# One encoder layer on eight cores: the first four chunks weight by weight, PSUM banks by least recent use, and a new order of requests

## The chip, the cores and the metric

The kernel runs on the 8 cores of one Trainium2 chip. Each core computes one of the eight batch elements; the cores exchange nothing, and they read the same weights from memory. The metric is the device time of the slowest core, in microseconds (us). TensorE is PE in the views, its weight load PEld, VectorE is DVE, ScalarE is ACT, GpSimd is POOL, and SyncE, which asks for most transfers, is SP.

## What is computed

```python
D_MODEL, SEQ, CHUNK = 1024, 4096, 128     # a batch element is 32 chunks of 128 rows
RET_HEADS, RET_DK, RET_DV, D_FF = 4, 128, 256, 2816

h = rmsnorm(x, g_pre_mix)
q, k, v, g, u, sv, a_ret, a_sgu = split(h @ w_in)
# retention: a forward and a backward scan over the chunks, each with its own decay per head
q, k = rotary(q), rotary(k) * 128 ** -0.5
o = retention(q, k, v, forward) + retention(q, k, v, backward, strict)
y_ret = (layernorm(o) * silu(g)) @ w_ret_o
# spatial gating: a 128 x 128 mixing of the rows of a chunk, in 4 groups of columns
z = layernorm(gelu(sv), sgu_ln_g, sgu_ln_b)
y_sgu = (gelu(u) * (w_spatial @ z + b_spatial)) @ w_sgu_o
x = x + rmsnorm((sigmoid(a_ret) * y_ret + sigmoid(a_sgu) * y_sgu) @ w_out, g_post_mix)
h2 = rmsnorm(x, g_pre_ffn)
hid = conv3(h2 @ w_up) + conv_b
a, b = split(hid)
x = x + rmsnorm((gelu(a) * b) @ w_down, g_post_ffn)
```

## The kernel before

Every engine has one program, written out by hand in the order in which it does its work; semaphores join them. An engine, and SP's list of transfers too, stands at the first wait that isn't met, and all behind it stands as well. There are three stages.

**First stage**, the backward pass over the 32 chunks (r = 0 to 31, the last rows of x first; some 365 us). Per chunk: SP loads 128 rows of x (`load_x`, six buffers); ScalarE squares and normalizes them (`square`, `normed`); TensorE transposes (`htrans`); VectorE copies the transpose to SBUF as hT (`ht`). TensorE makes the key product (8 matmuls of 512 columns, weights `wk_`), the value product in two column halves (16 matmuls, weights `wv_`), the state product of the chunk before (`kv_mm`, key B), and, LAG = 2 chunks behind, SV, the product for the gating branch (`sv`, 16 matmuls, weights in `wbuf` 0 and 1). VectorE multiplies the keys with the rotation (L1295 to L1298), POOL adds (L1554, L1555) and scales them (L1556). ScalarE copies values out of PSUM (L1060), copies the running state (`rbf_copy`) and takes the gelu of SV (`gating`). VectorE adds up the state (`r_update`), takes the statistics of the gating branch (`z_stats`) and writes z (`z_write`, L1241) into one of two halves of the tile kT. SP stores hT, keys, values, states and z into scratch memory for the next stage. z_write(m) waits until the store of z(m-2) has landed. In a chunk's turn SP first asks for the x of six chunks on, then for the stores of k and v (behind the waits L507 and L509), then for the state store (`store_rb`) and the z store (`store_z`, L479).

POOL asks for the transfers that cast weights from f32 to bf16: at the start identity, key weights (2 MB read, 1 MB written), value weights in two halves of rows (2 MB read each), and the two SV weights. At the chunks of CAST_R it casts further weight blocks, the first three into `wbuf`, the later ones into scratch memory. SP stores those three blocks in chunks 11, 15 and 19, 1 MB each.

At the start SP asks for x0, three small constants, x1, the rotation table of four chunks (`load_cs`), x2 to x5, the decay constants `dcs`, the next table, and 1 MB of constants in three transfers (`gposth`, `bspb`, `wspf`, the last in runs of 512 bytes). TensorE waits for both value halves at once (`d_kv[1]`, 32) in chunk 0, ahead of its value product, and does the chunks one after the other.

**Second stage**, forward over 8 tiles of 512 rows: queries, gates, attention inside a chunk (keys S, F, O), spatial mixing (SP), output products (SO, RO, WO). The weights come from scratch memory through five buffers. ScalarE's copies of the transposed keys go into the tile kT, so ahead of the first it waits for all z stores. **Third stage**: the gated MLP.

The eight PSUM banks are given out by a plan that is made when the program is built: `place(key, of, done, value)` takes a bank out of the group `of` in turn, and notes which semaphore frees it. `free` waits for that before the first matmul writes there. In the second stage the groups are BIG (six banks), SMALL (4 and 5), SMALL3, GBANKS (four, for the gates) and ABANKS (three).

Of the kernel before, what the change touches and what calls it, by code (L numbers as in the profile page):

```python
# [32 lines left out]
CAST_R = [2, 5, 8, 11, 14, 17, 20, 23, 26, 29]  # L33
NSV = 2
LAG = 2
# [14 lines left out]
def build_nc():  # L50
# [46 lines left out]
    with ExitStack() as cm:  # L97
# [23 lines left out]
        d_dc = sem("d_dc")  # L121
# [53 lines left out]
        with ExitStack() as p2:  # L175
# [77 lines left out]
            d_x, d_cs, d_kv, d_wc, d_w = sems("d_x", NX), sems("d_cs", 2), sems("d_kv", 2), sems("d_wc", NW), sems("d_w", NW)  # L253
# [93 lines left out]
            ALL, BIG, SMALL = tuple(range(8)), (0, 1, 2, 3, 6, 7), (4, 5)  # L347
            GBANKS, ABANKS, SMALL3 = (0, 1, 2, 3), (0, 1, 2), (4, 5, 3)
# [13 lines left out]
            for r in range(2):  # L362
                place(('H', r), ALL, v_hT, r + 1)
            for r in range(NCHUNK):
# [3 lines left out]
                for n in range(2):  # L368
                    place(('V', r, n), ALL, a_v, 2 * r + n + 1)
                if r > 0:  # L370
                    for hp in range(2):
                        place(('B', r - 1, hp), ALL, v_R, kv_val(r - 1, hp))
                if r == 2:
                    place(('W',), ALL, s_vset, 4)
                if r == 5:
                    place(('W1',), ALL, s_vset, 5)
                for m in range(r - LAG, r - LAG + 1 if r < NCHUNK - 1 else NCHUNK):
                    for n in range(2):
                        if m >= 0:
                            place(('SV', m, n), ALL, a_gs, 2 * m + n + 1)  # L380
            for j in range(NST + 1):
                for h in range(4):
                    if j < NST:
                        place(('Q', j, h), BIG, v_qm, 4 * j + h + 1)
                        place(('KT', j, h), SMALL, a_kt, 4 * j + h + 1)
                        place(('U', j, h), BIG, a_u, 8 * j + h + 1)
                if j > 0:
                    for c in range(CPS):
                        for n in range(2):
                            place(('WO', j - 1, c, n), BIG if j < NST else (4, 5, 6, 7), v_x1,  # L390
# [3 lines left out]
                for b in range(4, 8):  # L394
                    place(('U', j, b), BIG, a_u, 8 * j + b + 1)
                for t in range(-1, 24):
                    if 0 <= t < 8:
                        place(('G', j, t), GBANKS, v_g, 8 * j + t + 1)
                    elif 8 <= t < 16:
                        place(('AR', j, t - 8), ABANKS, a_tr, 8 * j + t - 8 + 1)  # L400
                    elif t >= 16:
                        place(('AS', j, t - 16), ABANKS, a_ts, 8 * j + t - 16 + 1)
                    few = SMALL if t < 8 else SMALL3
                    c = (t + 1) // 5
                    i = 4 * j + c
                    if (t + 1) % 5 == 0 and c < CPS:
                        place(('S', i), few, v_PT, i + 1)
                        if i < KV0:
                            place(('F', i, 0), few, v_R, kv_val(KV0 + i, 0))
                    c = t // 5  # L410
                    i = 4 * j + c
                    if t % 5 == 0 and c < CPS and i < KV0:
                        place(('F', i, 1), few, v_R, kv_val(KV0 + i, 1))
                    if t % 5 == 1 and c < CPS:
                        for hp in range(2):
                            place(('O', i, hp), (6, 7), a_on, 4 * i + 2 * hp + 2)
                    if t in SPAT_AT:
                        b = SPAT_AT.index(t)
                        place(('SP', j, b), few, v_y, 8 * j + b + 1)
                    if t in YT_AT:  # L420
                        c = YT_AT.index(t)
                        place(('YT', j, c), few, v_yr, 4 * j + c + 1)
                for b in range(8):
                    place(('SO', j, b), BIG, v_m1, 8 * j + b + 1)
                    place(('RO', j, b), BIG, v_m2, 8 * j + b + 1)
# [33 lines left out]
            def sync_prog(e):  # L459
# [32 lines left out]
                e.dma_start(out=gposth[:], in_=rows[0:1, :].to_broadcast([128, D])).then_inc(d_c2w, 16)  # L492
                e.dma_start(out=bspb, in_=bsprow.to_broadcast([128, 512]).rearrange("p (g n) -> p g n", g=4)).then_inc(d_c2w, 16)
                e.dma_start(out=wspf, in_=wsp.rearrange("g p q -> p g q")).then_inc(d_c2w, 16)
                for r in range(NCHUNK):
# [3 lines left out]
                    if r + NX < NCHUNK:  # L499
                        load_x(r + NX)  # L500
                    if c == 3 and u >= 1 and u + 1 < NST:
                        load_cs(u + 1)
                    if r % CPS == 2 and s > 0:
                        e.wait_ge(v_hT, 4 * u + 4)
                        e.dma_start(out=h_scr[s], in_=hTb[s % 2][:].rearrange("p k t -> p (k t)")).then_inc(d_hst[s % 2], 16)
                    if s > 0:
                        e.wait_ge(g_rot, 2 * r + 2)  # L507
                        e.dma_start(out=k_scr[s][:, c * 512:(c + 1) * 512], in_=kc[:, c, :]).then_inc(d_kst[c], 16)
                        e.wait_ge(a_v, 2 * r + 2)  # L509
# [9 lines left out]
                store_rb(KV0 - 1)  # L519

# [190 lines left out]
            def tensor_prog(e):  # L711
# [93 lines left out]

                e.wait_ge(d_ident, 16)
                htrans(0)
                htrans(1)
                for r in range(NCHUNK):
                    i = NCHUNK - 1 - r  # L810
                    s, c = divmod(i, CPS)
                    if r + 2 < NCHUNK:
                        htrans(r + 2)
                    e.wait_ge(v_hT, r + 1)
                    if r == 0:
                        e.wait_ge(d_kv[0], 16)
                    tokmm(p_k, ('K', r), hTb[s % 2], c, wk_)
                    if r == 0:
                        e.wait_ge(d_kv[1], 32)
# [918 lines left out]
```

## Time and profile before

| | us |
|---|---|
| median of 3 runs | 2257.88 |
| the runs | 2248.96, 2257.88, 2501.31 |
| profiled execution | 2246.62 |
| its span, core 6, the slowest | 2245.1 |
| spans of cores 0 to 7 | 2233.3, 2243.3, 2242.8, 2226.5, 2239.0, 2227.8, 2245.1, 2230.9 |
| TensorE busy on core 6 | 2165.7 (96% of the span) |

The profile is of one execution. Its page shows the busy share of each engine in 40 slices of 56 us, one digit each, in tenths. Other views group the waits of an engine by what released them, list instructions in order of time, give busy times in chosen stretches, and follow the chain of work that ended last.

### The profile page before, as it was taken

Reading aid. Unit: us, or ns where it says so; the run is one execution under the profiler, and the core shown is the slowest. Engines: PE = TensorE matmul, PEld = TensorE weight load, DVE = VectorE, ACT = ScalarE, POOL = GpSimd, SP = SyncE. Lnnn points to the kernel's source line nnn. Section 1 sums busy time; section 2 is a strip of 40 time slices with the busy share of each in tenths; the row PEclk is TensorE's granted clock in tenths of the full one; section 3 lists DMA queues with packets and bytes.
Section 4 is the critical chain, followed back from the end, with each engine's and each line's share of the span. In section 5 each row is a group of like instructions: output and inputs, shape, how many; then the busy total and the mean of one; then the engine's idle time right before and its main releaser. Section 6 shows DMA issues by size and latency. Waiting matters only on the chain.

```text
span 2245.1 us, 36567 instructions; the slowest of 8 cores (2226.5 to 2245.1 us)
## 1 busy us (share of the span) xinstructions
PE 2165.7 (96%) x11390; PEld 1080.2 (48%) x11605; DVE 1475.2 (66%) x3137; ACT 982.5 (44%) x1689; POOL 937.9 (42%) x1640
## 2 busy tenths in 40 slices
PE   2999899999999999999999999999999999999998
PEld 1454444545454545454545567444444444444443
DVE  1675667555555646464646478787888888788773
ACT  2695553424241414242424456545455455554442
POOL 2444444343534343434333344444444444444443
PEclk9999999999999999999999999999999999999999
DMA  9989987989999888989656880011111111111102
GB/s 186 229 212 220 229 189 158 216 295 209 282 231 271 218 275 211 275 221 257 228 186 223 279 304 21 37 57 57 57 57 57 57 57 57 57 44 51 33 34 85
DMA packets 113002, 360.50 MB, mean 161 GB/s; under 512 B 9904, under 2 KB 43824, under 8 KB 91952
## 3 DMA queue, kind: packets, MB, share of 16 engines
q1 hardware_dynamic: 78576, 319.83, 44.2%
q0 software_dynamic: 34240, 38.31, 13.1%
q8 instruction: 102, 1.67, 0.3%
q14 instruction: 84, 0.69, 0.1%
HBM read 325.89 MB, written 100.40 MB: 190 GB/s over the span
## 4 chain that ended last, share of the span: by engine, by line
PE 89%; DMA 6%; DVE 2%; issue 1%; POOL 1%; ACT 1%; SPq 0%; DVEq 0%; ACTq 0%; POOLq 0%
PE pb L722 32%; PE pb L772 25%; PE pb L802 13%; PE pb L715 12%; DMA z_scr<-kT 4%; DMA T<-w_in 2%; PE pb L729 1%; PE pb L736 1%; PE pb L915 1%; PE pb L932 1%; PE pb L754 1%; PE pb L918 1%; PE pb L921 1%; DVE acc L1343 0%; PE pb L784 0%
## 5 line engine op out<-in xcount | busy, mean ns | idle before, releaser
L772 PE MATMUL pb<-HB,WUP 128*128 128x512 bf16 (+1 forms) x3117 | 660.6, 355 | 6.4 <-DVE acc L1346 3.6
L722 PE MATMUL pb<-hT,wbuf 128*128 128x512 bf16 x2237 | 521.1, 379 | 3.5
L1670 POOL TENSOR_TENSOR actT<-acc 128x128 bf16<-128x128 f32 x704 | 300.0, 458 | 469.9 <-DVE acc L1359 422.5
L772 PEld LDWEIGHTS pb<-HB,WUP 128*128 128x128 bf16 x3168 | 308.7, 98 | 308.9 <-issue 5.7
L1085 ACT ACTIVATE acc<-pb,cb,cw 128x512 f32<-128x512 f32 x352 | 272.6, 775 | 396.5 <-PE pb L772 391.6
L802 PE MATMUL pb<-WDN,actT 128*128 128x512 bf16 x1334 | 340.5, 379 | 1.6
L722 PEld LDWEIGHTS pb<-hT,wbuf 128*128 128x128 bf16 x2304 | 219.5, 98 | 232.0 <-issue 0.6
L1357 DVE SCALAR_TENSOR_TENSOR acc<-pb,cw,acc 128x510 f32<-128x510 f32 x308 | 230.6, 749 | 1.6
L1353 DVE SCALAR_TENSOR_TENSOR acc<-pb,cw,acc 128x511 f32<-128x511 f32 x308 | 228.0, 740 | 0.0
L802 PEld LDWEIGHTS pb<-WDN,actT 128*128 128x128 bf16 x1364 | 131.7, 97 | 156.3
L1352 DVE SCALAR_TENSOR_TENSOR acc<-edge,cw,acc 128x1 f32<-128x1 f32 x308 | 98.0, 318 | 157.8 <-ACT acc L1085 157.6
L1636 POOL TENSOR_TENSOR sg<-tmp 128x512 bf16<-128x512 f32 x64 | 81.0, 1265 | 216.9 <-DVE tmp L1447 216.9
L1270 DVE SCALAR_TENSOR_TENSOR R<-R,dc,pb 128x256 f32<-128x256 f32 x240 | 100.4, 476 | 46.6 <-PE pb L736 46.5
L1096 ACT ACTIVATE kT<-pb 128x512 bf16<-128x512 bf16 x32 | 19.1, 597 | 239.5 <-PE pb L729 239.5
L722 PE MATMUL pb<-T,wbuf 128*128 128x512 bf16 x504 | 120.6, 379 | 2.8 <-ACT T L1143 2.3
L722 PE MATMUL pb<-yr,wbuf 128*128 128x512 bf16 x499 | 120.2, 379 | 0.7
L1090 ACT ACTIVATE acc<-acc 128x512 f32<-128x512 f32 x176 | 109.3, 621 | 17.5 <-DVE acc L1346 10.3
L715 PE MATMUL pb<-T,yr 128*128 128x512 bf16 x369 | 88.9, 399 | 27.6 <-DMA T<-w_in 21.4
L715 PE MATMUL pb<-wbuf,sg 128*128 128x512 bf16 x499 | 111.1, 379 | 0.7
L1615 POOL TENSOR_SCALAR smr<-mv 128x4 f32<-128x4 f32 x32 | 6.1, 191 | 236.5 <-DVE mv L1417 236.5
L1445 DVE SCALAR_TENSOR_TENSOR tmp<-T,pb 128x512 f32<-128x512 bf16 x64 | 44.0, 688 | 88.9 <-PE pb L722 88.5
L715 PE MATMUL pb<-T,hT 128*128 128x512 bf16 x368 | 84.3, 384 | 5.2 <-DVE tmp L1298 4.4
(162 smaller groups left out, 2923.8 us busy)
## 6 DMA issues: line engine op xcount, KB each, us to landing
wbuf<-wblk SPq DMA_DIRECT2D x117, 1024.0 KB, 8.8
xb<-x_scr SPq DMA_DIRECT2D x62, 512.0 KB, 4.1
out<-xb SPq DMA_DIRECT2D x31, 512.0 KB, 2.6
sg<-x SPq DMA_DIRECT2D x22, 512.0 KB, 12.8
wup_b<-w_up POOLq DMA_DIRECT2D x11, 1024.0 KB, 22.8
WUP<-wup_b SPq DMA_DIRECT2D x11, 1024.0 KB, 15.3
xr<-x SPq DMA_DIRECT2D x16, 512.0 KB, 7.5
yr<-x SPq DMA_DIRECT2D x16, 512.0 KB, 11.9
```

The source lines that it names most:

```text
L715: ins = e.matmul(bank(*key), lhsT=lhs[:, kb, c * 128:(c + 1) * 128], rhs=w[:, kb, :], start=(kb == 0), stop=(kb == 7))
L722: ins = e.matmul(bank(*key), lhsT=w[:, kb, (b % 4) * 128:(b % 4) * 128 + 128], rhs=rhs[:, kb, :], start=(kb == 0), stop=(kb == 7))
L772: ins = e.matmul(up_pair(K)[:, t * 512:t * 512 + 258] if j == 0 else up_bank(K), lhsT=WUP[ch // 4][:, kb, (ch % 4) * 128:(ch % 4) * 128 + ...
L802: ins = e.matmul(banks[4 + 2 * (P % 2) + n], lhsT=actT[:, q, :], rhs=WDN[:, jj, n * 512:(n + 1) * 512], start=(jj == 0), stop=(jj == NJ - 1))
L1085: act(out=acc[2 * (p % 2) + half][:], in_=u, func=AF.Identity, bias=cb[:, ch:ch + 1], scale=cw[:, ch, tap:tap + 1])._wait_ge(f_up, K + 1). ...
L1090: act(out=a[:], in_=a[:], func=AF.Gelu_apprx_tanh)._wait_ge(f_cv, 4 * p + 2).then_inc(f_ga, 1)
L1270: stt(out=R32[:, h, :], in0=R32[:, h, :], scalar=dc[:, d0 + h:d0 + h + 1], in1=src, op0=ALU.mult, op1=ALU.add).then_inc(v_R, 1)
L1352: stt(out=a[:, 0:1], in0=was[:, ch, 1:2], scalar=cw[:, ch, 1:2], in1=a[:, 0:1], op0=ALU.mult, op1=ALU.add)
L1353: stt(out=a[:, 1:512], in0=u[:, 0:511], scalar=cw[:, ch, 1:2], in1=a[:, 1:512], op0=ALU.mult, op1=ALU.add).then_inc(f_cv, 1)
L1357: stt(out=a[:, 2:512], in0=u[:, 0:510], scalar=cw[:, ch, 0:1], in1=a[:, 2:512], op0=ALU.mult, op1=ALU.add)._wait_ge(f_cv, 2 * K + 1)
L1636: tt(out=mT[:, b, :], in0=tmp[2 * (b % 2)][:], in1=tmp[2 * (b % 2) + 1][:], op=ALU.add)._wait_ge(v_m2, n + 1).then_inc(g_m, 1)
L1670: ins = tt(out=actT[:, slot[j, i, c4][0], :], in0=acc[2 * (p % 2)][:, c4 // 2, r], in1=acc[2 * (p % 2) + 1][:, c4 // 2, r], op=ALU.mult)
```

## The change

What it does, in the order of the diff:

- CAST_R, the chunks at which POOL asks for casts, goes from 2, 5, 8, ... to 4, 7, 10, ...; LAG goes from 2 to 5, so SV(m) comes in chunk m + 5, and five are left after the loop.
- `place` takes, out of a group, the bank whose last placement is the oldest. The groups become ALL (eight banks), LOW (0 to 5), HIGH (6 and 7), and ENDS for the last outputs.
- The value weights come as two halves of columns (512 of 1024 each, all rows), each with a semaphore of its own. TensorE does chunks 0 to 3 weight by weight: four key products, four first value halves, four second value halves with the state products between them, and transposes in between. The other engines' programs are put in the same order.
- SP asks at the start for x0 to x3 with a table and the small constants only; x4 after the key weights have landed, x5 and x6 after the first value half, x7 and the second table after the second. The decay constants follow in chunk 1, the 1 MB of constants in chunk 4; what uses them on POOL, VectorE and TensorE moves to later chunks. x8 and on are asked for from chunk 2 on.
- In a chunk's turn SP asks for the state store and the z store ahead of the h, k and v stores. Three z stores are left after the loop.
- ScalarE's exponentials for the decays come ahead of the second square. `ht` waits for SV of eight chunks before.

```diff
-CAST_R = [2, 5, 8, 11, 14, 17, 20, 23, 26, 29]
+CAST_R = [4, 7, 10, 13, 16, 19, 22, 25, 28, 30]
-LAG = 2
+LAG = 5
...
             def place(key, of, done, value):
-                n = turn.get(of, 0)
-                turn[of] = n + 1
-                b = of[n % len(of)]
+                b = min(of, key=lambda b: (turn.get(b, -1), b))
+                turn[b] = len(plan)
                 plan[key] = (b, last[b])
                 last[b] = (done, value)
...
+            def v_val(r, n):
+                return 4 * n + r + 1 if r < 4 else 2 * r + n + 1
...
                 load_x(1)
+                load_x(2)
                 load_cs(0)
-                for q in range(2, NX):
-                    load_x(q)
-                e.dma_start(out=dcs, in_=dconst[:, :, :]).then_inc(d_dc, 16)
+                load_x(3)
+                e.wait_ge(d_kv[0], 16)
+                load_x(4)
+                e.wait_ge(d_kv[1], 16)
+                load_x(5)
+                load_x(6)
+                e.wait_ge(d_kv[2], 16)
+                load_x(7)
                 load_cs(1)
-                e.dma_start(out=gposth[:], ...)
-                e.dma_start(out=bspb, ...)
-                e.dma_start(out=wspf, ...)
                 for r in range(NCHUNK):
...
+                    if r == 1:
+                        e.dma_start(out=dcs, in_=dconst[:, :, :]).then_inc(d_const, 16)
+                    if r == 4:
+                        e.dma_start(out=gposth[:], ...)
+                        e.dma_start(out=bspb, ...)
+                        e.dma_start(out=wspf, ...)
-                    if r + NX < NCHUNK:
+                    if r >= 2 and r + NX < NCHUNK:
                         load_x(r + NX)
...
+                    if r >= 2:
+                        store_rb(r - 2)
+                    if r >= LAG + 2:
+                        store_z(r - LAG - 2)
                     if r % CPS == 2 and s > 0:
                         e.wait_ge(v_hT, 4 * u + 4)
                         e.dma_start(out=h_scr[s], ...)
                     if s > 0:
...
-                    if r >= 2:
-                        store_rb(r - 2)
-                    if r >= LAG + 2:
-                        store_z(r - LAG - 2)
...
                 store_rb(KV0 - 1)
+                for m in range(NCHUNK - LAG - 2, NCHUNK):
+                    store_z(m)
...
                 htrans(0)
                 htrans(1)
-                for r in range(NCHUNK):
+                htrans(2)
+                e.wait_ge(d_kv[0], 16)
+                key_mm(0)
+                htrans(3)
+                for r in range(1, 4):
+                    key_mm(r)
+                e.wait_ge(d_kv[1], 16)
+                for r in range(4):
+                    value_mm(r, 0)
+                htrans(4)
+                e.wait_ge(d_kv[2], 16)
+                for r in range(4):
+                    value_mm(r, 1)
+                    if r > 0:
+                        back_mm(r - 1)
+                htrans(5)
+                for r in range(4, NCHUNK):
...
                 def ht(r):
                     s, c = divmod(NCHUNK - 1 - r, CPS)
-                    if r % CPS == 0 and r >= 2 * CPS:
-                        e.wait_ge(p_v, 2 * (r - CPS))
-                        e.wait_ge(p_sv, 2 * (r - CPS))
-                        e.wait_ge(d_hst[s % 2], 16 * (r // (2 * CPS)))
+                    if r >= 2 * CPS:
+                        e.wait_ge(p_sv, 2 * (r - 2 * CPS) + 2)
+                        if r % CPS == 0:
+                            e.wait_ge(d_hst[s % 2], 16 * (r // (2 * CPS)))
...
                 for n in range(2):
-                    e.dma_start(out=wv_[:, 4 * n:4 * n + 4, :], in_=w_in[n * 512:(n + 1) * 512, 1024:2048].rearrange(
-                        "(kb p) c -> p kb c", p=128)).then_inc(d_kv[1], 16)
+                    e.dma_start(out=wv_[:, :, n * 512:(n + 1) * 512], in_=w_in[:, 1024 + n * 512:1536 + n * 512].rearrange(
+                        "(kb p) c -> p kb c", p=128)).then_inc(d_kv[1 + n], 16)
```

## Rows read from the trace of the kernel before

**Rows 1.** The page: busy tenths of TensorE and DMA in 40 slices

```profile
PE   2999899999999999999999999999999999999998
...
DMA  9989987989999888989656880011111111111102
```

**Rows 2.** Spans of the cores and mean granted TensorE clock

```profile
core 5: 2227.8 us, clock 0.998
core 6: 2245.1 us, clock 0.998
```

**Rows 3.** Busy by stretch: core 6 (four), core 1, core 5; last PEclk, DMA share, GB/s

```profile
0.00:10.00 10.00, 0.00 (x0) 0.00 (x0) 0.00 (x0) 2.43 (x3) 5.99 (x13) 1.00 0.66 123
...
0.00:60.00 60.00, 19.22 (x90) 9.16 (x92) 8.32 (x15) 17.42 (x33) 14.58 (x29) 1.00 0.99 183
...
200.00:250.00 50.00, 43.23 (x228) 21.28 (x229) 26.13 (x55) 21.44 (x36) 16.54 (x29) 0.97 1.09 229
250.00:300.00 50.00, 46.54 (x240) 23.02 (x246) 33.46 (x71) 27.64 (x46) 22.70 (x39) 0.97 1.07 220
...
600.00:1200.00 600.00, 597.57 (x3270) 298.47 (x3269) 337.68 (x615) 196.58 (x396) 233.90 (x305) 1.00 0.84 241
...
0.00:60.00 60.00, 26.15 (x130) 12.79 (x131) 14.34 (x30) 22.46 (x41) 17.59 (x34) 1.00 1.02 221
```

**Rows 4.** Waits of TensorE on core 6: us in total, times, longest us

```profile
PE pb L715 <- DMA T<-w_in: 21.4, 2, 19.7
PE pb L729 <- ACT on L1007: 19.3, 3, 14.3
PE pb L715 <- DVE tmp L1298: 9.8, 4, 4.4
...
PE pb L722 <- ACT T L1143: 2.3, 3, 0.8
```

**Rows 5.** Timeline of core 6, first 72 us: start us, us, what [idle before]

```profile
22.20 0.28 ACT L1031 ACTIVATE zf<-cv,lg 128x1 f32<-128x1 f32 x1
...
24.01 3.57 PE L715 MATMUL pb<-T,yr 128*128 128x512 bf16 x8 [1.67 <-DMA T<-w_in]
...
47.33 6.38 PE L715 MATMUL pb<-T,yr 128*128 128x512 bf16 x16 [19.75 <-DMA T<-w_in]
...
65.90 3.62 PE L715 MATMUL pb<-wbuf,yr 128*128 128x512 bf16 x16
```

**Rows 6.** Chain that ended last, core 6: start us, us, what; two chunks, two stores

```profile
142.70 3.45 PE pb L715 x16
...
152.22 3.45 PE pb L715 x16
...
207.24 16.57 DMA z_scr<-kT
...
229.00 19.68 DMA z_scr<-kT
```

**Rows 7.** DMA queues, 12:24, 24:36, 48:60 us: packets, MB, share; q0 casts

```profile
q1 hardware_dynamic: 729, 2.45, 59.3%
q0 software_dynamic: 726, 0.80, 47.9%
...
q0 software_dynamic: 454, 0.92, 59.2%
q1 hardware_dynamic: 453, 1.14, 39.4%
...
q0 software_dynamic: 1544, 1.56, 106.2%
```

**Rows 8.** VectorE's wait, 150:300 us; z stores 200:300, 300:350: KB, us to landing

```profile
DVE kT L1241 <- DMA z_scr<-kT: 42.9, 10, 7.8
...
z_scr<-kT SPq DMA_DIRECT2D x9, 256.0 KB, 16.6
...
z_scr<-kT SPq DMA_DIRECT2D x6, 256.0 KB, 6.4
```

More of the change, by code:

```diff
@@ L804, in down, with key_mm, value_mm, back_mm @@
                     ins.then_inc(f_dn, 1)
+                def key_mm(r):
+                    s, c = divmod(NCHUNK - 1 - r, CPS)
+                    e.wait_ge(v_hT, r + 1)
+                    tokmm(p_k, ('K', r), hTb[s % 2], c, wk_)
+                def value_mm(r, n):
+                    s, c = divmod(NCHUNK - 1 - r, CPS)
+                    tokmm(p_v, ('V', r, n), hTb[s % 2], c, wv_[:, :, n * 512:(n + 1) * 512])
+                def back_mm(m):
+                    e.wait_ge(g_kz, m + 1)
+                    e.wait_ge(a_v, v_val(m, 1))
+                    for hp in range(2):
+                        kv_mm(('B', m, hp), (NCHUNK - 1 - m) % CPS, hp)
                 e.wait_ge(d_ident, 16)
@@ L1020, in rbf_copy @@
                             func=AF.Identity)._wait_ge(v_R, kv_val(m, hp)).then_inc(a_rb, 1)
-                for q in range(4):
-                    square(q)
-                    if q > 0:
-                        normed(q - 1)
+                square(0)
                 e.wait_ge(d_const, 16 * 3)
@@ L1033, in scalar_prog @@
                 ins.then_inc(s_aset, 1)
+                normed(0)
+                for q in range(1, 4):
+                    square(q)
+                    normed(q)
                 def decay(h):
@@ L1043, in decay, with value @@
                             s_z, 2 * h + 2).then_inc(s_aset, 1)
-                for r in range(NCHUNK):
-                    i = NCHUNK - 1 - r
-                    c = i % CPS
+                def value(r, n):
+                    c = (NCHUNK - 1 - r) % CPS
+                    if r >= CPS and n == 0:
+                        e.wait_ge(p_kv, 2 * (r - 3))
+                        e.wait_ge(d_vst[c], 16 * (r // CPS))
+                    act(out=v8[:, c, n * 512:(n + 1) * 512], in_=bank('V', r, n),
+                        func=AF.Identity)._wait_ge(p_v, v_val(r, n)).then_inc(a_v, 1)
+                square(4)
+                normed(4)
+                for r in range(4):
+                    value(r, 0)
+                square(5)
+                normed(5)
+                for r in range(4):
+                    value(r, 1)
+                    if r >= 2:
+                        rbf_copy(r - 2, rst[r - 2])
+                square(6)
+                normed(6)
+                rbf_copy(2, rst[2])
+                square(7)
+                for r in range(4, NCHUNK):
                     if 6 <= r < 14:
                         if r == 6:
-                            e.wait_ge(d_dc, 16)
+                            e.wait_ge(d_const, 16 * 4)
                         decay(r - 6)
@@ L1540, in gpsimd_prog, with key_sum @@
                     rstd(q)
[L1541 to L1545 removed]
+                def key_sum(r):
+                    c = (NCHUNK - 1 - r) % CPS
                     q4 = rt[r % 2]
@@ L1558, in gpsimd_prog @@
                            g_rot, 2 * r + 2).then_inc(g_kz, 1)
+                for r in range(4):
+                    key_sum(r)
+                    if r % 2 == 1:
+                        rstd(4 + r // 2)
+                rstd(6)
+                rstd(7)
+                for r in range(4, NCHUNK):
+                    if r + 4 < NCHUNK:
+                        rstd(r + 4)
+                    key_sum(r)
                     if r in CAST_R:
```

174 lines of the change are left out of this document (87 added, 87 removed).

## The prediction

> **What bounds the kernel now.** I read the page first [rows 1]: TensorE has work in every slice but the first, so only its idle time can be won, while the DMA engines are full in the first and second quarter. Then the spans [rows 2] and the stretches by core [rows 3]. Core 6, the slowest, has TensorE busy for 19.22 of the first 60 us, 40.8 us idle, and is idle 6.8 and 3.5 us in the two stretches from 200 to 300 us. From 600 to 1200 us core 1 is idle 2.4 us in 600. Core 5 ends 17.3 us before core 6, and its first 60 us alone hold 6.9 us more work. So the end follows the start and the stores of the first stage, one for one.
>
> The waits of TensorE [rows 4] name them: 21.4 us for the value weights, 19.3 us for the first transposed rows, 9.8 us behind VectorE's key products, which a store holds (below), and 2.3 us as the largest of the small waits of the middle stages.
>
> The timeline [rows 5] gives the start: the first key product runs at 24.01, TensorE then stands 19.75 us until 47.33, when all value weights are there, and the first SV product begins at 65.90. At full rate 16 matmuls take 3.45 us [rows 6], 0.216 us each, which is 2.4 GHz. The work done by 65.90 is then 3 chunks of 24 matmuls (15.5), five transposes of 0.45, two state products of 0.43 and 0.2 for w_spatial, 18.9 us. The start has lost 65.9 - 18.9 = 47.0 us.
>
> **What sets the weights' arrival.** The queue rows [rows 7] cover stretches of 12 us. With both queues loaded they pass equally many packets (726 against 729, 454 against 453), so the casting queue, at 1 to 2 KB a packet, gives way to rows of x at 4 KB. A written MB costs the 16 engines 7.7 us in the casting queue (0.592 x 12 us for 0.92 MB) to 8.2 us (1.062 x 12 us for 1.56 MB), and 3.3 us in the plain one ((7.1 + 4.7) us for 3.59 MB in the first two stretches). A test on the kernel before: three weight loads (3.03 MB by 7.7), 5.4 MB of x, tables and constants (by 3.3) and 3.4 us of engines idle at first (share 0.66 of the first 10 us [rows 3]) make 23.3 + 17.8 + 3.4 = 44.5 us; measured 47.3.
>
> The Trainium skill (DMA: Bandwidth & Descriptors, Anatomy of one DMA) fits a software DMA as 2.0 us plus its bytes over 436 GB/s. As an estimate that is 6.8 us for the 2 MB that each weight load reads, so all three would be there at about 20 us, and the sum would hold no wait for values at all. The trace disagrees, with 47.33 us [rows 5], and the measurement decides.
>
> **The change, part by part.**
>
> *Loads at the start.* SP asks at once for x0 to x3, one table and three small constants only, 2.3 MB; x4 follows the landing of the key weights, x5 and x6 that of the first value half. Key weights: 3.4 + 7.7 + 2.3 x 3.3 = 18.7, taken as 19.5 (24.0 before). First value half, beside x4: + 7.7 + 1.7 = 28.9. Second, beside x5 and x6: + 7.7 + 3.3 = 39.9. The halves move in packets of 1 KB where before it was 2 KB: between nothing and 0.5 us a MB (8.2 against 7.7); I take 0.3 and have 40.5, against 47.3.
>
> *Weight by weight.* Until 19.5 only three transposes are done (1.4), 18.1 lost. Slow start: after the long wait, 16 matmuls took 6.38 us instead of 3.45 [rows 5, 6], 0.40 us each, near the 0.43 of 1.2 GHz; 2.9 lost. Keys 0 to 3 and a transpose (7.4 of work) end at 29.8, when the first half is there. Four half-values and a transpose end at 37.2; 3.3 of waiting for the second half. Lost 24.3. Up to the first SV, now in the sixth chunk, stand 6 x 5.2 + 8 x 0.45 + 5 x 0.43 = 36.9 of work: it is due at 61.2, its second half at 62.9. ScalarE's exponentials, VectorE's four rotations and POOL's sums, moved with the keys, end inside the waits for weights: nothing. Without that cover the ten exponentials (0.19 us apart [rows 5]) would cost 2 us once.
>
> *What is late next.* The second half of SV(0) needs the last of the four value and gating weight casts, which stand in one queue: 2 x 8.2 = 16.4 us from 40.5 if alone. But now the four chunks run 2 us apart, not 9.5 us, and behind them SP asks within 10 us for x7 to x9, a table, four k and v stores, the decay constants, two states and an h store: 16 requests of 128 rows, 5.1 MB. They take turns with the 2048 packets of the casts: 16.4 + 5.1 x 3.3 = 33.2. The last cast lands at 57 at best and 74 at worst. Equal turns are what [rows 7] show under load, so I take 72: 9 us of waiting and 2 us at the slow rate behind it. Lost 35.3 against 47.0: **11.7 us gained**. Bounds: 22.7 with no wait; 4.7 if x10 binds, which ScalarE squares ahead of value copies and which now stands behind 1 MB of constants asked for at chunk 4: 3.4 + 5.1 x 8 + 10.4 x 3.3 = 78.5, 16 us after 62.9, and 2 of slow rate.
>
> *States and z stores first.* The store of z(m) is now asked for after the v copy of its turn, and VectorE writes z(m+2) only when it has landed. From 150 to 300 us VectorE waited 42.9 us so, in 10 waits [rows 8], and TensorE 9.8. Landing took 16.6 us there. Two chunks are 19.0 us, and 5.2 us of them pass between a landing (223.8) and the next request (229.0) [rows 6]. With the request right behind the write, landings up to some 17.5 us fit. But every request is slow there, x rows too, under casts and 1 MB weight stores, and a faster TensorE lengthens that queue. Bounds 0 and 9.8 us; I take 6. Casts two chunks later change it little.
>
> *Five chunks of lag.* ht(r) now waits for SV(r-8), which TensorE does ahead of the transpose that ht(r) waits for anyway: nothing. The tail has five SV instead of two, the same work moved, 3.45 us each; ScalarE's and VectorE's part of one is shorter. On SP the last z stores end the list: a rival below.
>
> *Banks by least recent use.* In the first stage eight uses a chunk on eight banks give the old turn. In the middle stages banks 4 and 5 came back after two uses, now after six; gate products (1.7 us each) come back after six uses of all kinds, some 6 us, instead of four of their own, 7 us. Bounds: 2.3 gained (the small wait of [rows 4]), or 3 lost at eight stages of 0.4; I take 1 gained.
>
> Sum: 11.7 + 6 + 1 = 18.7 us off the profiled execution of 2246.6 (span 2245.1 and 1.5 around it) is 2228. Beside it the runs shown lie at 2249 and 2258, so I put the median at **2230 us**.
>
> **Rivals.**
> 1. *The loads bind, whatever their order* (0.23). The engines are full for 90 us [rows 1] and the change takes no byte away. The start gains 4.7 and z 1: 2241. For it: the 33 us above. Against it: x10 and the constants can be late by a chunk before a value copy is. The Trainium skill (DMA: Bandwidth & Descriptors, Rules for kernel authors) advises issuing a DMA early and waiting for it late. Holding back x4 to x7 goes against that, and by that rule this rival would hold.
> 2. *No new wait* (0.22). SV weights land by 61, z never waits, banks give 2: 22.7 + 9.8 + 2 = 34.5, 2212. For it: from 48 to 60 us the casting queue had the engines nearly alone [rows 7]. Against it: that was with chunks 9.5 us apart.
> 3. *The tail turns it round* (0.05). ScalarE may not copy KT before the last z store has landed, as both use kT. z25 is asked for about 1 us after the loop, z27 needs its landing; with a landing of L the last is down 3 + 2L after the loop. TensorE has 17 us of SV and 12 us until eight banks are full. It decides from L = 13; at 20 us [rows 6] it costs 14 and 3 of slow rate, and the z gain is gone: 2246.6 - 11.7 + 17 = 2252, slower than before. Against it: from 300 us on z landed in 6.4 [rows 8].
>
> **The numbers.** My own case has 0.45 and a range of 2220 to 2238; 0.05 is for what I don't see. From 2207 (rival 2 with weights 5 us sooner) to 2256 (rival 3 and a slow pair of runs) lie 0.8. A measurement of this kernel tells 2%, 45 us, from no change. Faster by that takes all of rival 2 and high runs before, half of its chance: 0.11. Slower by it takes 2303: 0.02.
>
> **What would show it.** Right: first key product near 19.5, value halves from 30 and 40.5, SV(0) from 61 and then a wait on wbuf of 9 us; under 15 us of z waits on VectorE from 150 to 300; none for kT near 360. Wrong: key weights still at 24; SV weights by 61 (rival 2); TensorE standing for x rows or constants (rival 1).

## The result and the profile after

| | before | after |
|---|---|---|
| runs on this chip, us | 2247.5 to 2501.3, median 2253.4 | 2230.1 to 2591.4, six runs, median 2258.0 |
| profiled execution | 2246.6 | 2232.0 |
| its spans, mean of 8 cores, and slowest | 2236.1, 2245.1 | 2220.7, 2230.4 |

The ratio of after to before is 0.9911, with an interval of 0.9892 to 0.9931: about 20 us faster, 16 to 24 by the interval. In some executions of either kernel a die is granted a lower clock and the time is longer; such runs are left out of every ratio, which leaves 2230.1, 2232.0 and 2232.4 after and 2247.5, 2248.8, 2249.0 and 2257.9 before. The two profiled executions differ by 14.6 us, and the mean spans of their cores by 15.4.

The page of after, as [rows 1], and the spans, as [rows 2]:

```profile
PE   5799899999999999999999999999999999999998
...
DMA  9999967999999888889566860011111111111102
```
```profile
core 5: 2222.6 us, clock 0.994
core 6: 2230.4 us, clock 0.994
```

TensorE's first slice went from 2 to 5 tenths. The busy times by stretch, as [rows 3], of core 6 and then of core 1:

```profile
0.00:60.00 60.00, 34.81 (x181) 17.94 (x185) 20.44 (x41) 29.06 (x50) 21.11 (x39) 0.94 1.01 196
60.00:110.00 50.00, 38.53 (x200) 18.42 (x202) 23.25 (x51) 30.14 (x47) 15.98 (x26) 0.90 0.95 239
200.00:250.00 50.00, 47.58 (x259) 23.94 (x263) 26.22 (x53) 24.35 (x39) 17.26 (x31) 1.00 1.08 234
250.00:300.00 50.00, 44.32 (x233) 21.82 (x236) 33.74 (x70) 28.56 (x48) 23.35 (x41) 0.93 0.98 236
```
```profile
600.00:1200.00 600.00, 600.00 (x3317) 303.51 (x3315) 340.82 (x628) 199.20 (x397) 234.11 (x301) 1.00 0.85 245
```

15.6 us more work lie in the first 60 us of core 6, but the next stretch now has 11.5 us idle and a granted clock of 0.90. In the 600 us of core 1 stand 47 more matmul records than before. The waits of TensorE on core 6, as [rows 4]:

```profile
PE pb L758 <- ACT on L1056: 21.5, 4, 10.5
PE pb L744 <- ACT v L1100: 10.1, 1, 10.1
PE pb L744 <- DVE tmp L1352: 7.7, 2, 5.5
PE pb L744 <- DMA T<-w_in: 3.4, 2, 2.5
```

Waiting for weights fell from 21.4 us to 3.4. In its place stand transposed rows (L758, 21.5 against 19.3) and a wait of 10.1 us for one value copy of ScalarE. The timeline of TensorE on core 6, as [rows 5]:

```profile
20.95 3.29 PE L744 MATMUL pb<-T,yr 128*128 128x512 bf16 x8 [0.88 <-DMA T<-w_in]
...
39.73 3.40 PE L744 MATMUL pb<-T,yr 128*128 128x512 bf16 x15 [2.51 <-DMA T<-w_in]
...
52.83 1.01 PE L758 MATMUL pb<-identb,on 128*128 128x128 bf16 x8 [4.49 <-ACT on L1056]
...
68.59 3.61 PE L744 MATMUL pb<-wbuf,yr 128*128 128x512 bf16 x16
...
94.25 1.01 PE L744 MATMUL pb<-T,hT 128*128 128x512 bf16 x2 [10.14 <-ACT v L1100]
```

The weights came as forecast: keys at 20.95 (19.5 forecast), second value half at 39.73 (40.5). SV(0) begins at 68.59 and waits for nothing, where I had it at 61.2 with 9 us of waiting behind it. The new stand ends at 94.25. What the stands that end at 52.83 and 94.25 wait for is on ScalarE; its timeline, core 6:

```profile
47.49 0.60 ACT L1100 ACTIVATE v<-pb 128x512 bf16<-128x512 f32 x1 [0.53 <-PE pb L744]
...
48.82 0.63 ACT L1068 ACTIVATE Rbf<-R 128x512 bf16<-128x512 f32 x1 [0.15 <-DVE R L1335]
49.36 1.04 ACT L1050 ACTIVATE junk<-sg 128x1024 bf16<-128x1024 f32 x1
...
51.43 1.15 ACT L1056 ACTIVATE on<-sg,ss 128x1024 bf16<-128x1024 f32 x1 [0.94 <-POOL ss L1608]
...
63.16 1.06 ACT L1050 ACTIVATE junk<-sg 128x1024 bf16<-128x1024 f32 x1 [6.41 <-DMA sg<-x]
72.67 1.06 ACT L1050 ACTIVATE junk<-sg 128x1024 bf16<-128x1024 f32 x1 [5.31 <-DMA sg<-x]
92.48 1.06 ACT L1050 ACTIVATE junk<-uT 128x1024 bf16<-128x1024 f32 x1 [11.21 <-DMA uT<-x]
93.53 1.06 ACT L1100 ACTIVATE v<-pb 128x512 bf16<-128x512 f32 x2
```

The stand of 4.49 us, for the transpose of x6, is no wait for the load of x6. ScalarE begins the square of x6 (49.36) right behind the last value copy of the first four chunks and the copies of their states, and without any wait for the row of x. Its program has that square behind those copies, and the last of them need TensorE's last value and state products. All eight cores show this stand, with 4.49 or 4.50 us.

The later stand is of the other kind. Squares of x stand in ScalarE's program ahead of value copies (L1100) of an earlier chunk. The last square shown waits 11.21 us for x10, the copies come right behind it, and TensorE gets its bank 0.7 us later. The chain of waits of core 6, up to 120 us, says why x10 is late (start us, us, what):

```profile
50.48 4.30 SPq L539
54.87 3.35 SPq L541
...
58.27 1.33 SPq L522
...
59.65 1.80 SPq L523
61.49 1.74 SPq L525
...
63.33 29.13 DMA uT<-x
```

SP asks for the 1 MB of constants (L522 to L525) ahead of x10, so that x10 is asked for only at 63.33, and it then takes 29.13 us. Some requests themselves have become slow: 4.30 us for a store of keys, where the one at 48.23 took 0.52. The queues from 12 to 24 us (packets, MB, share of the engines' time), as [rows 7]:

```profile
q0 software_dynamic: 1395, 1.41, 82.4%
q1 hardware_dynamic: 381, 1.11, 28.1%
```

With x4 to x7 held back the casting queue passed 1395 packets, where before it had 726 beside 729. VectorE's wait for z stores from 150 to 300 us, as [rows 8]:

```profile
DVE kT L1306 <- DMA z_scr<-kT: 26.3, 5, 11.1
```

It was 42.9 us in 10 waits. Core 6 is one of the three with the longest waits: they now lie from 4.2 to 30.0 us, 17.6 in the mean, against 36.9 to 44.5 and 41.5 before. TensorE behind it (DVE tmp) went from 9.8 to 7.7 only on core 6.

**Where the time went, core 6.** The first query product of the second stage begins at 359.01 instead of 364.72: 5.7 us. The third stage is as long as it was. The other 9 us of the 14.6 come in the second stage, whose weights, transfers and work are the same. It loads z once a tile, seven times; these rows give the duration of the requests in ns (least, median, most) and their first and last start in us, for the z loads of SP, core 6, before and then after:

```profile
L629 SPq DMA_DIRECT2D T<-z_scr x7: 386/429/690, 471.6 to 1173.4; - x7
```
```profile
L658 SPq DMA_DIRECT2D T<-z_scr x7: 433/542/602, 465.5 to 1159.8; - x7
```

Six tiles took 701.8 us before and 694.3 after: 1.25 us a tile. All cores agree: 700.5 to 702.1 us before, 692.3 to 695.6 after. No wait row shows it. The timeline of TensorE of the same piece of a tile, before and then after:

```profile
748.13 0.39 PE L891 MATMUL pb<-qT,kT 128*128 128x128 bf16 x4
748.50 0.38 PE L736 MATMUL pb<-v,kz 128*128 128x256 bf16 x2
748.74 1.89 PE L722 MATMUL pb<-hT,wbuf 128*128 128x512 bf16 x8
750.75 0.38 PE L736 MATMUL pb<-v,kz 128*128 128x256 bf16 x2
```
```profile
739.07 0.39 PE L940 MATMUL pb<-qT,kT 128*128 128x128 bf16 x4
739.30 0.38 PE L765 MATMUL pb<-v,kz 128*128 128x256 bf16 x2
739.51 1.89 PE L751 MATMUL pb<-hT,wbuf 128*128 128x512 bf16 x8
741.24 0.38 PE L765 MATMUL pb<-v,kz 128*128 128x256 bf16 x2
```

From S to F it was 0.37 us, now 0.23; from the gate product to the next F 2.01, now 1.73. Such gaps of 0.14 and 0.28 us stand in no row of the waits: the ends of matmuls are modelled and reach over them. From S to F it was 0.37 or 0.38 us in 6 of the 24 chunks of these six tiles and 0.22 or 0.23 in the others, and is that in all 24 now. The two kinds of gap shown make up about 0.4 of the 1.25 us a tile, by the starts in the timeline; the rest lies in other places of a tile that are not shown here.

### The profile page after: what moved, and what is told of

It is laid out like the page before. It is cut to its first block, busy times and chain, and to the rows that moved or that the text cites. A ratio compares the mean times of both kernels' runs of the same rounds, so it can differ in the third digit from the quotient of the medians.

```text
span 2230.4 us, 36583 instructions; the slowest of 8 cores (2213.1 to 2230.4 us)
## 1 busy us (share of the span) xinstructions
PE 2161.8 (97%) x11390; PEld 1082.2 (49%) x11605; DVE 1473.4 (66%) x3137; ACT 983.4 (44%) x1689; POOL 937.5 (42%) x1640
## 4 chain that ended last, share of the span: by engine, by line
PE 90%; DMA 5%; DVE 2%; issue 1%; SPq 1%; ACT 0%; POOL 0%; DVEq 0%; ACTq 0%; POOLq 0%
PE pb L751 32%; PE pb L801 26%; PE pb L831 13%; PE pb L744 13%; DMA z_scr<-kT 2%; DMA T<-w_in 2%; DMA uT<-x 1%; PE pb L758 1%; PE pb L765 1%; PE pb L981 1%; PE pb L964 1%; PE pb L970 1%; PE pb L783 1%; PE pb L967 1%; DVE acc L1414 0%
## 5 line engine op out<-in xcount | busy, mean ns | idle before, releaser
L744 PE MATMUL pb<-T,hT 128*128 128x512 bf16 x368 | 88.9, 397 | 19.0 <-ACT v L1100 10.1
## 6 DMA issues: line engine op xcount, KB each, us to landing
wup_b<-w_up POOLq DMA_DIRECT2D x11, 1024.0 KB, 23.5
```

What stands on the lines that cost most here:

```text
L744: ins = e.matmul(bank(*key), lhsT=lhs[:, kb, c * 128:(c + 1) * 128], rhs=w[:, kb, :], start=(kb == 0), stop=(kb == 7))
```

## The experiments

Three readings are told apart. The start and the z stores give nearly all of it, as the forecast's sum has it (18 of 19). Or half of it comes from the banks (theory B in the quoted texts). And for what is left to gain, beyond both kernels: either SP's order makes the new waits, or the transfers' own time binds, so that a wait taken away comes back elsewhere (rival 1 of the forecast, theory C).

For all kernels, this is the idle time of TensorE: stretch less busy time, mean of the eight cores of the profiled execution, in us. In e1, e6 and e15 it is the mean of six cores: the other two had a granted clock of 0.983 or 0.984, and on those of e6 TensorE had no idle time at all after 60 us. The ratio is to the kernel before.

| kernel | 0:60 | 60:110 | 110:200 | 200:300 | sum | ratio |
|---|---|---|---|---|---|---|
| before | 38.2 | 0.6 | 0.1 | 5.1 | 44.0 | 1 |
| after | 23.8 | 7.6 | 0.6 | 2.9 | 34.9 | 0.9911 |
| e1, old banks | 23.0 | 7.9 | 0.6 | 2.3 | 33.7 | 0.9957 |
| e2, banks alone | 38.5 | 0.5 | 0.1 | 4.3 | 43.4 | 0.9957 |
| e3, x not held | 27.5 | 4.2 | 0.6 | 3.3 | 35.6 | 0.9912 |
| e8, row halves | 28.5 | 2.2 | 0.6 | 4.5 | 35.8 | 0.9927 |
| e5, z last | 23.9 | 6.7 | 0.9 | 4.9 | 36.4 | 0.9939 |
| e4, constants late | 23.9 | 2.6 | 2.5 | 9.4 | 38.4 | none |
| e6, x early | 23.0 | 5.1 | 3.7 | 2.3 | 34.1 | 0.9943 |
| e7, both | 23.4 | 1.4 | 3.3 | 4.4 | 32.5 | 0.9921 |
| e9, weight stores late | 23.4 | 7.7 | 0.6 | 2.2 | 33.9 | 0.9898 |
| e10, e7 and e9 | 23.5 | 1.2 | 2.4 | 3.0 | 30.1 | 0.9934 |
| e14, four z buffers | 23.3 | 6.8 | 0.6 | 0.7 | 31.3 | 0.9888 |
| e15, e10 and e14 | 22.7 | 0.2 | 0.1 | 0.1 | 23.0 | 0.9863 |

**Banks.** e1 is after with the old groups and turns in the second stage; e2 is before with the new ones there.

```diff
 # e1_old_banks, against after
-                        place(('Q', j, h), ALL, v_qm, 4 * j + h + 1)
-                        place(('KT', j, h), ALL, a_kt, 4 * j + h + 1)
+                        place_turn(('Q', j, h), BIG, v_qm, 4 * j + h + 1)
+                        place_turn(('KT', j, h), SMALL, a_kt, 4 * j + h + 1)
...
-                            place(('F', i, 0), LOW, v_R, kv_val(KV0 + i, 0))
+                            place_turn(('F', i, 0), few, v_R, kv_val(KV0 + i, 0))
 # e2_banks_alone, against before
-                            place(('F', i, 0), few, v_R, kv_val(KV0 + i, 0))
+                            place_lru(('F', i, 0), LOW, v_R, kv_val(KV0 + i, 0))
```

> The changed kernel with the bank plan of the kernel before in the second stage only (its groups, taken in turn); everything else as changed. Theory B (the trace after: the seven loads of z, one a tile, go from 701.8 us between first and last to 694.3): the banks are worth 1.25 us a tile, so some 9 us come back, about 2239 us, and the distance between the first and last z load goes back to 702. Theory A (my forecast: the banks are worth 1 us): about 2231, and the distance stays near 694.

> The kernel before with only the bank plan of the second stage changed (least recent use, new groups). Theory B: 9 us less than before, about 2238 us, the first stage unchanged (first query product near 364.7 us on core 6), the z loads 694 us apart. Theory A: 1 us less, 2246, z loads 702 apart. If the two parts add up, this run and the one with the old banks lie near the same time, each about half of the way.

Measured: e1 0.9957 (0.9938 to 0.9975), e2 0.9957 (0.9941 to 0.9973). The z loads of core 3, e1 and then e2:

```profile
L665 SPq DMA_DIRECT2D T<-z_scr x7: 393/483/730, 451.6 to 1153.0; - x7
```
```profile
L641 SPq DMA_DIRECT2D T<-z_scr x7: 422/501/639, 464.7 to 1159.1; - x7
```

Six tiles take 701.4 us with the old banks and 694.4 with the new, whatever the start was. On all cores it is 699.3 to 704.2 us in e1 and 691.2 to 694.7 in e2. By the ratios each half is worth 0.43% of 2249, 9.7 us, and 0.9957 times 0.9957 is 0.9914: they add up to the whole. The intervals leave 6 to 13 us for the banks (e2) and 6 to 14 for the rest (e1). Two of the nine runs in e1's ratio, 2248.3 and 2248.8, had a pair of cores at a clock of 0.984; the other seven average 2235.3, which is 12.7 us below the kernel before on that chip. So the banks give some 9.7 us, not 1, and all the rest together 10 to 13, not 17.7.

**The order at the start.** e3 asks for x4 to x7 at once; e8 brings the value weights in halves of rows again, so that TensorE has to wait for both.

```diff
 # e3_x_not_held
                 load_x(3)
-                e.wait_ge(d_kv[0], 16)
                 load_x(4)
-                e.wait_ge(d_kv[1], 16)
                 load_x(5)
                 load_x(6)
-                e.wait_ge(d_kv[2], 16)
                 load_x(7)
 # e8_row_halves
-                    e.dma_start(out=wv_[:, :, n * 512:(n + 1) * 512], in_=w_in[:, 1024 + n * 512:1536 + n * 512].rearrange(
+                    e.dma_start(out=wv_[:, 4 * n:4 * n + 4, :], in_=w_in[n * 512:(n + 1) * 512, 1024:2048].rearrange(
...
                 e.wait_ge(d_kv[1], 16)
+                e.wait_ge(d_kv[2], 16)
```

> The changed kernel, but with x4 to x7 asked for at once at the start and not after the weights. Forecast's arithmetic: 2 MB more ahead of the weights, key weights 4 us later (24.5), second value half the same as changed plus 2 us at most, so some 3 us slower at the start. Theory B: the later wait is for x rows, and x6, for which TensorE stood 4.5 us at 48, is there; the start loses 3 us and gets 4 back, so the same time within 2 us, 2230.

> The changed kernel with the value weights in halves of rows, as before, so that no value product can start before both halves are there; still four keys first. Forecast: TensorE stands from about 31 to 40 us instead of 2.5 us, 7 us slower, 2238. Theory B: the second value half is no later, and the x rows that bind in chunks 4 to 7 come no later either, so the 7 us are taken out of waits that follow (4.5 us for x6, 10.1 us in chunk 7): 0 to 2 us slower, 2231.

e3: 0.9912 (0.9894 to 0.9929), no other than after. The first 60 us lose 3.7 us (27.5 for 23.8) and the next 50 give 3.4 back. The Trainium skill (DMA: Bandwidth & Descriptors, Rules for kernel authors) advises issuing a DMA early and waiting for it late; holding x4 to x7 back neither paid nor cost. The quoted text expected the stand of 4.5 us for x6 to go. It stays: with x6 asked for at the start, core 6 shows it as long as after does:

```profile
56.76 1.01 PE L755 MATMUL pb<-identb,on 128*128 128x128 bf16 x8 [4.49 <-ACT on L1053]
```

So it is the order of ScalarE's program and not the load. e8: 0.9927 (0.9909 to 0.9945), some 3.6 us behind after, the intervals overlapping. The timeline of TensorE, e8, core 1:

```profile
37.83 9.46 PE L744 MATMUL pb<-T,yr 128*128 128x512 bf16 x32 [6.90 <-DMA T<-w_in]
```

TensorE stands 6.90 us for both halves, and most of it comes back from 60 to 110 us (2.2 idle instead of 7.6). The work that after has done sooner by 60 us is followed by longer waits there.

**The z stores.** e5 asks for state and z last in a chunk's turn, as before.

```diff
-                    if r >= 2:
-                        store_rb(r - 2)
-                    if r >= LAG + 2:
-                        store_z(r - LAG - 2)
...
+                    if r >= 2:
+                        store_rb(r - 2)
+                    if r >= LAG + 2:
+                        store_z(r - LAG - 2)
```

> The changed kernel with the state and z stores asked for after the h, k and v stores again. Forecast: these two moved were worth 6 us, so 2236. Theory B: the waits for z were worth 2 us on the mean of the cores (idle from 200 to 300 us: 5.5 us a core before, 2.9 after), so 2232; VectorE's wait for z stores from 150 to 300 us rises from 26 us to some 40.

0.9939 (0.9922 to 0.9957). VectorE's wait from 150 to 300 us, e5, core 4:

```profile
DVE kT L1306 <- DMA z_scr<-kT: 41.5, 8, 9.2
```

That is the 42.9 of before, but on one of its two worst cores: the eight lie from 10.1 to 42.3 us, 30.2 in the mean, between the 17.6 of after and the 41.5 of before. The run is 0.28%, 6 us, behind after. The overlapping intervals leave room for anything from nothing to some 12 us. The mean idle time says 2.0 from 200 to 300 us (4.9 less 2.9) and 1.5 in all (36.4 less 34.9).

**The new waits, one at a time.** e4 asks for the constants in chunk 16 and moves what uses them; e6 asks for x eight chunks ahead; e7 does both, with the constants in chunk 25; e9 stores the three 1 MB weight blocks eight chunks later.

```diff
 # e4_consts_late (e7_x_early_consts_late: 25), the users later too
-                    if r == 4:
+                    if r == 16:
 # e6_x_early, e7_x_early_consts_late
-                    if r >= 2 and r + NX < NCHUNK:
-                        load_x(r + NX)
+                    if r + NX + 2 < NCHUNK:
+                        load_x(r + NX + 2)
 # e9_wstores_late
-                    if r % 4 == 3 and 2 <= u <= NW - NSV + 1:
-                        b = NSV + u - 2
+                    if r % 4 == 3 and 4 <= u <= NW - NSV + 3:
+                        b = NSV + u - 4
```

> The changed kernel with the 1 MB of constants (three transfers, one in runs of 512 bytes) asked for in chunk 16 instead of chunk 4, and what uses them moved behind. Theory B: the wait of 10.1 us in chunk 7 is ScalarE's value copy behind the square of x10, whose load stood behind these constants (asked for at 63.3, landed at 92.5). Without them x10 lands some 10 us sooner: that wait falls to under 3 us, and the first stage ends 5 to 8 us sooner, about 2223 us. Rival: the engines are short of time for all the bytes, the wait moves to a later x and nothing is won, 2229 to 2231.

> The changed kernel with x asked for eight chunks ahead instead of six (x8 and x9 ahead of the first k and v stores; the buffer has been free since ScalarE normalized x two chunks before). Theory B: x8 to x10 land 10 us and more sooner, the waits of ScalarE on x (43 us in ten places) mostly go, TensorE no longer stands 10.1 us in chunk 7, 2222 us. If the stage is instead short of transfer time altogether, TensorE's wait moves to the SV weights (72 us in my forecast) and less than 3 us are won.

> The changed kernel with both: x asked for eight chunks ahead, and the 1 MB of constants asked for in chunk 25, what uses them in chunks 28 to 31. With the constants in chunk 16 TensorE lost 4 to 14 us at 200 to 250 us, and with x early alone VectorE stood for the constants in chunk 6 and TensorE lost some 9 us from 60 to 150. Theory B (each byte is cheap only where nobody waits, and x and the constants each hold an in-order engine): with both out of the way TensorE has under 3 us of idle time from 60 to 200 us, and the kernel takes 2220 to 2224. Rival (short of transfer time altogether): the idle time comes back in another wait, 2230.

> The changed kernel with the three 1 MB stores of cast weights in chunks 19, 23 and 27 instead of 11, 15 and 19, out of the full stretch from 150 to 290 us into the one from 300 to 350 us, where the DMA share was 0.71. Theory C: waits for z stores fall by half and TensorE's 2.9 us a core from 200 to 300 us with them; 2 to 3 us won, 2228. Rival (nothing but the order of SP's own list matters): same time, 2231.

e4 took 2231.5, 2256.1, 2290.5 and 2561.5, with a lower clock on cores 6 and 7 or on a whole die in the last three, and has no ratio; e6 0.9943 (0.992 to 0.9966), 2225.9 to 2245.2; e7 0.9921 (0.9905 to 0.9937); e9 0.9898 (0.9837 to 0.9958), 2228.1 and 2229.3. None is told from after, where e4, e6 and e7 were expected at 2220 to 2224 if the wait aimed at was the bound. e4, e6 and e7 took away or shortened what they aimed at and met the next wait; e9 left the waits for z (from 200 to 300 us 2.2 idle for 2.9). TensorE's waits from 60 to 350 us, e4 on core 6:

```profile
PE pb L744 <- DVE tmp L1352: 12.0, 1, 12.0
```

and e6, core 2, with VectorE's wait from 60 to 150 us:

```profile
PE pb L765 <- DVE CT L1379: 3.7, 1, 3.7
PE pb L758 <- DVE qx L1397: 2.9, 1, 2.9
...
DVE gposth L1395 <- DMA qx<-wsp: 9.5, 1, 9.5
```

In e4 the idle time from 60 to 110 us fell from 7.6 to 2.6 us, and that from 200 to 300 rose from 2.9 to 9.4, where the constants now stand ahead of z stores. In e6 VectorE stands 9.5 us for the constants in chunk 6. To this point everything spoke for rival 1: the engines are full and the wait only moves.

**All of it.** e10 is e7 and e9 together. e14 is after with four z buffers instead of two; e15 is e10 with four. The two more lie in `xr`, whose tiles are free then. z_write(m) waits for the store of z(m-4). Two semaphores are shared to make room, and nothing of the work changes.

```diff
 # e14_four_z, e15_all_four_z
-            zst = [kT[:, 2 * k:2 * k + 2].rearrange("p c h n -> p (c h n)") for k in range(2)]
+            zst = [kT[:, 2 * k:2 * k + 2].rearrange("p c h n -> p (c h n)") for k in range(2)] + [
+                r[:, 0:512].bitcast(BF16) for r in xr]
...
-                    elif m >= 2:
-                        e.wait_ge(d_zst[m % 2], 16 * (m // 2))
+                    elif m >= 4:
+                        e.wait_ge(d_zst[m % 4], 16 * (m // 4))
```

> The changed kernel with x eight chunks ahead, constants in chunk 25 and weight stores in chunks 19, 23 and 27. With x early and constants late alone the time did not move (ratio 0.9921 against 0.9911): idle time left chunks 4 to 8 and came back at 110 to 150 and 200 to 250 us behind z stores. Theory C: with the 3 MB of stores out of that stretch as well, idle time after 60 us falls under 5 us a core, 2222. If the idle time again comes back somewhere, 2230, and the first stage has no slack left in the orders tried.

> The changed kernel with four buffers for z instead of two, so that VectorE's write waits for a store of four chunks before and not of two. This takes the waits for z stores away (26 us of VectorE, 7.7 us of TensorE on core 6 in the changed kernel, 2.9 us a core from 200 to 300 us). Theory C (the engines are full there, so the late bytes bind something else): x rows, or stores of keys and values, become late instead and under 2 us are won, 2229. Rival (the chain of two buffers itself is the bound): idle time from 200 to 300 us is nil on all cores, 3 to 6 us won on the slowest, 2226.

> The kernel with x eight chunks ahead, constants in chunk 25, weight stores in chunks 19, 23 and 27, and four buffers for z. With two buffers the mean over the cores' spans was 2216 against 2221 for the changed kernel, but the slowest core, 2228, still lost 17 us of TensorE behind z stores. If the two-buffer chain is the last bound, all cores have under 3 us of idle time between 60 and 350 us and the slowest ends near 2216, ratio 0.986. If the bound is transfer time, waits for x or for values come in their place and it stays at 2225 to 2228.

e10: 0.9934 (0.9898 to 0.997), the lowest five runs 2224.6 to 2230.2; 6.6 us of idle time a core are left from 60 to 300 us, where under 5 were expected. Its waits of VectorE from 150 to 350 us and of TensorE from 60 on, core 0:

```profile
DVE kT L1306 <- DMA z_scr<-kT: 36.5, 7, 11.6
```
```profile
PE pb L744 <- DVE tmp L1352: 17.3, 5, 7.9
```

Here only the z chain is left; core 7 of the same execution waits 0.3 us for it. e14 takes that alone: 0.9888 (0.987 to 0.9905), 2221.4 to 2223.8; VectorE has no wait for a z store any more, and TensorE keeps this one behind x10 (core 6):

```profile
PE pb L745 <- ACT v L1101: 8.8, 3, 7.5
```

e15: 0.9863 (0.9826 to 0.9901); the lowest four of its eight runs took 2210.0 to 2213.7, against 2245.6 to 2251.5 for ten of the eleven of the kernel before on that chip. (The profiled execution, which the ratio counts, took 2237.2: cores 2 and 3 were granted a clock of 0.984, and the other six cores ended at 2203.6 to 2208.7.) Its core 0:

```profile
60.00:110.00 50.00, 50.00 (x281) 25.21 (x279) 35.69 (x74) 44.15 (x66) 20.59 (x35) 1.00 1.06 276
...
200.00:250.00 50.00, 50.00 (x273) 24.84 (x272) 34.05 (x72) 29.79 (x48) 21.23 (x37) 1.00 1.07 217
```

The DMA share is 1.06 and 1.07, as high as ever, and TensorE has no idle time in these stretches. That ends rival 1's ground from 60 us on: full DMA engines did not bind there. What bound was engines that do their lists in order, each a few transfers ahead, and a z chain two buffers deep. x10, the constants and z each hid the next one. By their ratios e7 stands 2 us behind after, e9 3 and e14 5 ahead, none surely told from nothing; together they are 11 us ahead of after by the ratios, whose intervals overlap a little, and 20 by the fastest runs of each, on two chips. In idle time from 0 to 300 us e10 alone takes off 4.8 us, e14 alone 3.6 and both 11.9.

The first 60 us are another matter. They keep 22.7 us of idle time in e15, and no run tells whether fewer bytes would gain there: a kernel with seven casts cut to an eighth, all of them later, was planned and gave no time. Of the 22.7 us, 4.49 are the stand for x6, which every core shows in every kernel here but before and e2; the square of x6 further up in ScalarE's program was not tried.

## Why the prediction was right in its time and wrong in its sum

The time was 2230 for 2230.1 to 2232.4, the gain 18.7 us for about 20. That is luck: the terms for the start and for the banks missed in opposite directions by about as much. The sum itself was for the profiled execution, 2228, and that took 2232.0, 14.6 us less than before and not 18.7.

- **Weights' arrival: right.** Key product 19.5 forecast, 20.95 measured; second value half 40.5, measured 39.73. The price per MB was a little high: from 12 to 24 us the casting queue shows 7.0 us a MB (82.4% of 12 us for 1.41 MB), and the same stretch before, which the forecast left out of its 7.7 to 8.2, shows 7.2 (47.9% for 0.80 MB).
- **Loss in the first part: right in kind.** The mean idle time in the first 60 us fell by 14.4 us.
- **What is late next: failed.** The step said SV weights, 9 us. On core 6 the second SV block landed 61.0 us after its request at 5.9, at 67, where I took 72 between 57 and 74. But TensorE came later than I had it, 68.59 instead of 61.2. Of these 7.4 us, 4.49 are the stand for the transpose of x6 and 1.7 the slow clock behind it: 24 matmuls took 6.90 us at a granted clock of 0.72, where 5.2 is the time at 2.4 GHz. The forecast had the order of ScalarE's work at nothing ("end inside the waits for weights: nothing"), which left out that the square of x6 stands behind the value and state copies of four chunks. Another 0.89 is a wait for POOL (L1624). So the wait for SV weights had gone before it began (in e14, whose SV(0) began at 65.89, 0.7 us of it is there). The wait that came was the one I had as the lower bound: x10 behind the constants. I argued that it "can be late by a chunk before a value copy is"; ScalarE's stand of 11.21 us is longer than a chunk, which with its SV product takes 9.7 us here (72.49 to 82.23). That the constants ahead of it are the cause, e4 shows: without them the idle time from 60 to 110 us is 2.6 us for 7.6. The bound said 78.5 for x10; it landed at 92.5. It was asked for at 63.33, behind requests that took 4.30 and 3.35 us and 4.9 for the constants, which no row before had made me count, and needed 29.13; how much of the 14 us each of the two cost is open.
- **The start's term: too large.** 11.7 forecast, for core 6. There the first query product came 5.7 us sooner, and 2.1 of that are shorter waits behind z: 3.6 us, below the lower bound of 4.7. Over all cores start and z together are 10 to 13 us (e1) for 17.7. By mean idle time up to 200 us the start is 6.9 (38.9 less 32.0), and part of that the slower clock took back.
- **z stores first: its size stays open, and is more likely below the forecast.** 6 forecast, 6 by the ratio of e5, with nothing to 12 allowed; but 2.1 by core 6's wait row and 2.2 by the mean idle time from 200 to 300 us (5.1 to 2.9), of which e5 gives back 2.0. VectorE's waits fell to 26.3 us on core 6 and 17.6 in the mean, not under 15 as I asked of the trace.
- **Banks: mis-sized by ten.** 1 us forecast with a bound of 2.3, 9.7 measured (6 to 13 by e2). The failed step is the bound, read from the one small row of the wait list [rows 4]. But gaps such as those of 0.14 and 0.28 us, by which a matmul begins late, are under the modelled ends of the matmuls before them, and sum to 1.25 us a tile. A count shows it: 3270 matmul records in 600 us of core 1 [rows 3], now 3317, 1.4% more, of which the busy time alone had shown 2.4 us. (e1 has 3287 there and e2 3301; over the cores the mean is 3263 before, 3265 in e1, 3298 in e2 and 3309 after.)
- **Lag and casts: no cost seen.** No run takes them alone. ScalarE has no wait for z stores near 360 us: rival 3 did not come, nor did rival 2. Of rival 1 the sign came, TensorE standing for an x row behind the constants, but not its time (2241), and e15 took its reason away from 60 us on.

## What to carry to other kernels

A bank that comes back 0.2 us late shows in no wait row: to size it, compare the period of a repeated event or the matmuls per stretch, and try the allocation alone. When transfers are late and several in-order engines wait on them, a wait removed alone only uncovers the next; take them away together before calling the DMA engines the bound. A stand that keeps its length to 0.01 us on every core and in every variant, here 4.49, is more likely an order inside a program than a transfer. Order the requests by which in-order engine would stand, and what would stand behind it, not by which engine uses the data.

## What the runs showed of the hardware that was not expected

- A request for a transfer on SP took 0.3 to 0.5 us in quiet stretches, and up to 4.67 us from 50 to 70 us on core 6 (4.30, 3.35, 3.93 and 4.67 the longest; others beside them 0.45 to 1.80), when both queues were loaded. SP's list is an engine that can be late.
- With fewer x rows asked for, the casting queue took up what they left: 1395 packets in 12 us with 381 of the other queue beside them, where before it was 726 and 729.
- Cores 2 and 3 of e15, cores 4 and 5 of e1 and cores 6 and 7 of e6 show a clock of 0.983 or 0.984 in the profiled execution, the other six 0.995 or more: in these three it came in both cores of a neighbouring pair.
